# High and low parts side by side in DRAM for the attention loads of an encoder block

**Profiler page.** The page is one execution under the profiler, slowest core; times in us unless marked ns, Lnnn a source line. Parts: engine busy times, 40 slices in busy tenths (PEclk is TensorE's granted clock), DMA queues, the critical chain, the costliest instruction groups (busy, mean ns, idle before and its releaser), DMA issues. The chain is left out here.

```text
span 2632.8 us, 37087 instructions
## 1 busy us (share of the span) xinstructions
PE 2344.1 (89%) x12238; PEld 1992.3 (76%) x12239; DVE 1279.1 (49%) x1939; ACT 1021.5 (39%) x1761; POOL 835.9 (32%) x795
## 2 busy tenths in 40 slices
PE   3899999899998789985899999369999999999990
PEld 2688887788886678885899999358888888888870
DVE  7201122100000667775633333666866757798775
ACT  4211111111111667774322221045655646676653
POOL 4255665520000011111322231133533435364441
PEclk9999999999999899997999999679999999999995
DMA  4145657632211877754744442377977979899977
GB/s 150 59 144 160 192 191 209 177 118 72 72 64 60 224 196 183 184 130 112 230 151 146 146 144 93 130 235 253 343 243 228 313 224 332 256 376 328 314 261 271
DMA packets 233537, 507.63 MB, mean 193 GB/s; under 512 B 25200, under 2 KB 91120, under 8 KB 232304
## 3 DMA queue, kind: packets, MB, share of 16 engines
q1 hardware_dynamic: 160128, 340.77, 39.0%
q0 software_dynamic: 32032, 93.35, 14.5%
q10 hardware_dynamic: 41296, 72.50, 7.7%
HBM read 385.08 MB, written 121.44 MB: 192 GB/s over the span
## 5 line engine op out<-in xcount | busy, mean ns | idle before, releaser
L408 DVE TENSOR_TENSOR pj_w_lo<-pj_w_raw,pj_w_hi 128x1024 fp32r<-128x1024 f32 x38 | 53.6, 1413 | 615.3 <-ACT pj_w_hi L300 615.1
L300 ACT ACTIVATE pj_w_hi<-pj_w_raw 128x1024 fp32r<-128x1024 f32 x38 | 40.2, 1060 | 587.1 <-PE pj_bank L459 517.7
L459 PE MATMUL pj_bank<-pj_hT_hi,pj_w_hi 128*128 128x512 f32 x960 | 258.7, 392 | 10.1 <-DVE pj_f_lo L425 6.6
L459 PE MATMUL pj_bank<-pj_hT_lo,pj_w_hi 128*128 128x512 f32 x960 | 258.5, 391 | 0.0
L459 PE MATMUL pj_bank<-pj_hT_hi,pj_w_lo 128*128 128x512 f32 x960 | 257.8, 391 | 0.0
L1920 POOL TENSOR_TENSOR ex_wd_lo<-weights_raw_d,ex_wd_hi 128x1024 fp32r<-128x1024 f32 x64 | 191.5, 3014 | 131.4 <-ACT ex_wd_hi L1948 131.4
L459 PEld LDWEIGHTS pj_bank<-pj_hT_hi,pj_w_hi 128*128 128x128 f32 x960 | 181.1, 189 | 48.3 <-issue 7.0
L459 PEld LDWEIGHTS pj_bank<-pj_hT_lo,pj_w_hi 128*128 128x128 f32 x960 | 181.4, 189 | 37.9
L459 PEld LDWEIGHTS pj_bank<-pj_hT_hi,pj_w_lo 128*128 128x128 f32 x960 | 181.4, 189 | 37.7
L2002 DVE TENSOR_TENSOR ex_wd_lo<-weights_raw_d,ex_wd_hi 128x1024 fp32r<-128x1024 f32 x64 | 163.8, 2598 | 11.1 <-ACT ex_wd_hi L1948 11.0
L1511 PE MATMUL mg_y_ps<-mg_aT_hi,mg_w_hi 128*128 128x256 f32 x512 | 149.1, 291 | 13.7 <-DVE mg_gated L1422 6.9
(11 more groups left out here) (277 smaller groups left out, 5713.4 us busy)
## 6 DMA issues: line engine op xcount, KB each, us to landing
weights_raw_g<-in_w_exp_gate_dram SPq DMA_DIRECT2D x128, 512.0 KB, 6.1
weights_raw_u<-in_w_exp_up_dram SPq DMA_DIRECT2D x128, 512.0 KB, 8.9
weights_raw_d<-in_w_exp_down_dram SPq DMA_DIRECT2D x128, 512.0 KB, 6.7
pj_w_raw<-in_w_feat_dram SPq DMA_DIRECT2D x38, 512.0 KB, 4.7
scratch_gates<-pj_f_hi ACTq DMA_DIRECT2D x32, 512.0 KB, 5.0
mg_g_in<-scratch_gates SPq DMA_DIRECT2D x128, 128.0 KB, 3.2
pj_x_in<-in_x_dram SPq DMA_DIRECT2D x16, 512.0 KB, 3.5
scratch_qk<-pj_f_hi ACTq DMA_DIRECT2D x16, 512.0 KB, 5.0
```

The costliest lines, as they stand in the source:

```text
L300: act.activation(w_hi[n % 2][:], w_raw[n % 2][:], ACT.Copy).then_inc(whi_done, 1)
L408: dve.tensor_tensor(w_lo[n % 2][:], w_raw[n % 2][:], w_hi[n % 2][:], ALU.subtract).then_inc(wlo_done, 1)
L459: last = pe.matmul(eight[4 * p + b][:], w[p][:, k * P:(k + 1) * P], h[:, k, b * NB:(b + 1) * NB], start=(k == 0 and n == 0), stop=(k == KD ...
```

**Starting point.**

| what | before |
|---|---|
| median of 3 runs | 2640.75 us (2631.76 to 2641.11) |
| the profiled execution's own time | 2634.54 us |
| its span in the profile | 2632.8 us |
| TensorE busy | 2344.1 us (89%) |
| VectorE, ScalarE, GpSimd busy | 1279.1, 1021.5, 835.9 us |
| granted TensorE clock, mean | 0.955 |
| bytes moved by DMA | 507.63 MB in 233537 packets |
| read from DRAM, written | 385.08 MB, 121.44 MB |

**Reference program.**

```python
h = rmsnorm(x, norm_mix)                       # 2048 tokens, 1024 features
qa, ka, va, qb, kb, vb = split(h @ w_in)       # A: 8 query, 2 key/value heads of 64; B: 8 heads of 64
qa, ka = rope(qa), rope(ka)
ya = windowed_attention_with_sinks(qa, ka, va) @ w_o_a    # own chunk of 64 and the one before
yb = chunked_attention(qb, kb, vb, rel_bias) @ w_o_b      # own chunk and 8 before, softmax(q k / 8 + bias)
gates = sigmoid(h @ w_branch_gate + b_branch_gate)
x = x + (gates[0] * ya + gates[1] * yb) @ w_out
x = x + hierarchical_moe(rmsnorm(x, norm_ffn))            # 32 experts, two for each token
out = rmsnorm(x, norm_final)
```

**Patch.**

`qk` now holds for each feature row its high part and then its low part; `q_swap` is a new scratch tensor with the queries' parts in the other order, which the projection fills with a second store of each query buffer. `rot_q` and `rot_k` are laid out in the same way (`rot_k` in both orders, by four stores of a chunk where there were two). A stack of 128 rows then has high and low rows alternating, and is one load. The two matmuls become stack times stack and swapped stack times stack.

```diff
 def stores_from(s, low):
-    return 16 * sum(per[kind] for kind in KINDS[:s])
+    queries = min(max(s - A_TILES, 0), QK_TILES // 2)
+    return 16 * (sum(per[kind] for kind in KINDS[:s]) + queries)
...
-                                    rot_q[part, head // 4, :, c * (NB // CHUNK):(c + 1) * (NB // CHUNK), head % 4, :],
+                                    rot_q[head // 4, :, part, c * (NB // CHUNK):(c + 1) * (NB // CHUNK), head % 4, :],
...
-                            pool.dma_start(rot_k[part, :, cols], turned[:].bitcast(F32)).then_inc(ro_stored, 16)
-                    stores = 4 if r < ROPE_TILES - 1 else 2
-
-                    pool.wait_ge(ro_stored, (c + 1) * (stores * 16) + r * (SEQ // NB) * 64)
+                            for order in range(2):
+                                pool.dma_start(rot_k[order, :, part ^ order, cols], turned[:].bitcast(F32)).then_inc(ro_stored, 16)
+
+                    pool.wait_ge(ro_stored, (c + 1) * 64 + r * (SEQ // NB) * 64)
...
-                            act.dma_start(qk[low, s - A_TILES, :, cols], buffer[half][:].bitcast(F32)).then_inc(stored[half], 16)
+                            act.dma_start(qk[s - A_TILES, :, low, cols], buffer[half][:].bitcast(F32)).then_inc(stored[half], 16)
+                            if s - A_TILES < QK_TILES // 2:
+                                act.dma_start(q_swap[s - A_TILES, :, 1 - low, cols], buffer[half][:].bitcast(F32)
+                                              ).then_inc(stored[half], 16)
...
-                sp.dma_start(k_st[p][:DH, cols].bitcast(F32), qk[0, k, rows, cols]).then_inc(landed, 16)
-                sp.dma_start(k_st[p][DH:, cols].bitcast(F32), qk[1, k, rows, cols]).then_inc(landed, 16)
-                for part, both in enumerate((q_hi, q_lo)):
-                    for low in range(2):
-                        sp.dma_start(both[p][low * DH:(low + 1) * DH, cols].bitcast(F32), qk[part, q, rows, cols]
-                                     ).then_inc(landed, 16)
+                for stacked, src in ((k_st, qk[k, rows]), (q_st, qk[q, rows]), (q_sw, q_swap[q, rows])):
+                    sp.dma_start(stacked[p][:, cols].bitcast(F32), src.rearrange("d a n -> (d a) n")[:, cols]
+                                 ).then_inc(landed, 16)
...
-                for part, keys in enumerate((ak_hi, ak_lo)):
-                    for low in range(2):
-                        sp.dma_start(keys[low * DH:(low + 1) * DH, padded_cols].bitcast(F32), rot_k[part, rows, cols]
-                                     ).then_inc(ak_in[c], 16)
+                for order, keys in enumerate((ak_st, ak_sw)):
+                    sp.dma_start(keys[:, padded_cols].bitcast(F32),
+                                 rot_k[order, rows].rearrange("d a n -> (d a) n")[:, cols]).then_inc(ak_in[c], 16)
...
-                for part in range(2):
-                    sp.dma_start(aq_st[seg % 2][part * DH:(part + 1) * DH, :, :].bitcast(F32),
-                                 rot_q[part, g, :, first:first + SEG_WINDOWS, :, :].rearrange("d w h q -> d w (h q)")
-                                 ).then_inc(aq_in[seg % 2], 16)
+                sp.dma_start(aq_st[seg % 2][:].bitcast(F32).rearrange("p w n -> p (w n)"),
+                             rot_q[g].rearrange("d a w h q -> (d a) (w h q)")[:, first * Q_HEADS * CHUNK:
+                                                                             (first + SEG_WINDOWS) * Q_HEADS * CHUNK]
+                             ).then_inc(aq_in[seg % 2], 16)
...
-                    pe.matmul(s_ps[:, c:c + w], q_hi[hd % 2][:, tok], k_st[hd % 2][:, keys], start=True, stop=False)
-                    last = pe.matmul(s_ps[:, c:c + w], q_lo[hd % 2][:, tok], k_st[hd % 2][:, keys], start=False, stop=True)
+                    pe.matmul(s_ps[:, c:c + w], q_st[hd % 2][:, tok], k_st[hd % 2][:, keys], start=True, stop=False)
+                    last = pe.matmul(s_ps[:, c:c + w], q_sw[hd % 2][:, tok], k_st[hd % 2][:, keys], start=False, stop=True)
...
-    rot_q = scratch("rot_q", (2, KV_HEADS, DH, WINDOWS, Q_HEADS, CHUNK))
-    rot_k = scratch("rot_k", (2, P, SEQ))
-    qk = scratch("qk", (2, QK_TILES, P, SEQ))
+    rot_q = scratch("rot_q", (KV_HEADS, DH, 2, WINDOWS, Q_HEADS, CHUNK))
+    rot_k = scratch("rot_k", (2, P, 2, SEQ))
+    qk = scratch("qk", (QK_TILES, P, 2, SEQ))
+    q_swap = scratch("q_swap", (QK_TILES // 2, P, 2, SEQ))
```

More of the change, by code:

```diff
@@ L147, in stores_from, with project @@
     per = {PLAIN: 0 if low else 1, SPLIT: 1, TOKENS: 2, GATE: 0 if low else 1}
-    return 16 * sum(per[kind] for kind in KINDS[:s])
-def project(nc, x, norm_mix, w_feat, gate_bias, rope_cos, rope_sin, ident, feat, rot_q, rot_k, qk, v_b, gates):
+    queries = min(max(s - A_TILES, 0), QK_TILES // 2)
+    return 16 * (sum(per[kind] for kind in KINDS[:s]) + queries)
+def project(nc, x, norm_mix, w_feat, gate_bias, rope_cos, rope_sin, ident, feat, rot_q, rot_k, qk, q_swap, v_b, gates):
     with Stage(nc, "pj") as st:
@@ L562, in a_step, with attend @@
     return A_BASE.get(u - phase)
-def attend(nc, qk, v_b, band, feat, rot_q, rot_k, sinks, ident, attT, sums):
+def attend(nc, qk, q_swap, v_b, band, feat, rot_q, rot_k, sinks, ident, attT, sums):
     with Stage(nc, "at") as st:
         k_st = [st.sb(f"k_st{p}", [P, SEQ], F32R) for p in range(2)]
-        q_hi = [st.sb(f"q_hi{p}", [P, SEQ], F32R) for p in range(2)]
-        q_lo = [st.sb(f"q_lo{p}", [P, SEQ], F32R) for p in range(2)]
+        q_st = [st.sb(f"q_st{p}", [P, SEQ], F32R) for p in range(2)]
+        q_sw = [st.sb(f"q_sw{p}", [P, SEQ], F32R) for p in range(2)]
         v_st = [st.sb(f"v_st{p}", [P, NT, 2, DH], F32R) for p in range(2)]
@@ L587, in attend @@
         av_raw = st.sb("av_raw", [P, CHUNK + SEQ])
-        ak_hi = st.sb("ak_hi", [P, CHUNK + SEQ], F32R)
-        ak_lo = st.sb("ak_lo", [P, CHUNK + SEQ], F32R)
+        ak_st = st.sb("ak_st", [P, CHUNK + SEQ], F32R)
+        ak_sw = st.sb("ak_sw", [P, CHUNK + SEQ], F32R)
         av_st = st.sb("av_st", [P, WINDOWS, KV_HEADS, V_COLS], F32R)
@@ L636, in attend @@
         block = st.block()
-        QK_LOADS = 6
+        QK_LOADS = 3
         K_COLS = SEQ // K_PARTS
@@ L749, in _ @@
             pool.memset(av_raw[:, :CHUNK], 0.0).then_inc(padded, 1)
-            pool.memset(ak_hi[:, :CHUNK].bitcast(F32), 0.0).then_inc(padded, 1)
-            pool.memset(ak_lo[:, :CHUNK].bitcast(F32), 0.0).then_inc(padded, 1)
+            pool.memset(ak_st[:, :CHUNK].bitcast(F32), 0.0).then_inc(padded, 1)
+            pool.memset(ak_sw[:, :CHUNK].bitcast(F32), 0.0).then_inc(padded, 1)
             pool.memset(av_st[:, :, :, DH:DH + 2].bitcast(F32), 1.0).then_inc(padded, 1)
@@ L1037, in a_scores @@
                 if s % GROUP_STEPS % 4 == 0:
-                    pe.wait_ge(ak_in[s % GROUP_STEPS // 4], 64 * (g + 1))
+                    pe.wait_ge(ak_in[s % GROUP_STEPS // 4], 32 * (g + 1))
                 if s % SEG_STEPS == 0:
-                    pe.wait_ge(aq_in[seg % 2], 32 * (seg // 2 + 1))
+                    pe.wait_ge(aq_in[seg % 2], 16 * (seg // 2 + 1))
                 if s > 0:
@@ L1048, in a_scores @@
                     out, q = ax_ps[:, i * P:(i + 1) * P], aq_st[seg % 2][:, s % SEG_STEPS * 2 + i // 2, rows]
-                    pe.matmul(out, q, ak_hi[:, keys], start=True, stop=False)
-                    last = pe.matmul(out, q, ak_lo[:, keys], start=False, stop=True)
+                    pe.matmul(out, q, ak_st[:, keys], start=True, stop=False)
+                    last = pe.matmul(out, q, ak_sw[:, keys], start=False, stop=True)
                 last.then_inc(a_scored, 1)
@@ L2293, in encoder_block @@
     x2, h2 = scratch("x2", (SEQ + P, D)), scratch("h2", (SEQ, D))
-    project(nc, x, norm_mix, w_feat, gate_bias, rope_cos, rope_sin, ident, feat, rot_q, rot_k, qk, v_b, gates)
-    attend(nc, qk, v_b, band, feat, rot_q, rot_k, sinks, ident, attT, sums)
+    project(nc, x, norm_mix, w_feat, gate_bias, rope_cos, rope_sin, ident, feat, rot_q, rot_k, qk, q_swap, v_b, gates)
+    attend(nc, qk, q_swap, v_b, band, feat, rot_q, rot_k, sinks, ident, attT, sums)
     with Stage(nc, "routes") as st:
```

**Estimate beforehand.** It took TensorE as the projection's limit and, in attention, expected load changes to shorten only the first wait. From 2640.75 us it took 2 to 3 us (first load 2, output stores at most 1), giving 2638 us, between 2629 and 2648.

**After the run.** New time over old: 0.9937, so faster.

The changed kernel took 2620.99 us (median of 4 runs, 2617.73 to 2622.97), the kernel before 2638.21 us in the same comparison. The ratio is 0.9937 with a 95% interval of 0.9924 to 0.9950: faster by 17 us. A second comparison, on another occasion, gave 2621.20 us against 2636.87 us, ratio 0.9943 (0.9927 to 0.9958).

A forecast was written before the change was run, and what follows sets the result against it.

The forecast's parts named there:

- The projection carries the extra stores without a wait of TensorE: Projection: sixteen more 512 KB query stores add 8.4 MB, DMA share rises from 0.59 to about 0.90, no wait on TensorE.
- The first load gets 2 us shorter: Start of attention stage: three issues take about 1.9 us where six took 3.7; wait falls from 9.9 to about 8 us.
- The same bytes at 246 GB/s, so 6.4 us for the first load whatever its shape: First attention load: unchanged 1.57 MB at 194/0.79 = 246 GB/s need 6.4 us.
- Fuller or fewer transfers shorten only the first wait, since the scores matmul waits for a load only once: Attention stage: scores matmul waits for a load once, 16.7 us at the start; later loads are issued a head ahead.
- a microsecond at most: Attention stage: fewer issues may also free the output stores a little, gaining at most a microsecond.
- A DMA share of 0.79 while TensorE is busy for 89 of 100 us, so the loads hold nothing up later on: Attention stage: DMA share 0.79 at 194 GB/s, TensorE busy 89.0 of 100 us; only the first wait can shorten.

**Why the prediction was wrong.**

The prediction was 2638 us, between 2629 and 2648, and no change that matters; the measured time was 2621 us, outside the range and faster by 0.6%. The main cause of the outcome: a load of 64 rows into one half of the partitions moves a 4096-byte packet in 252 ns at the median, a load over all partitions in 159 ns. In a burst of loads at the start of a head, with the DMA share at 1.00, they moved 259 GB/s before and 341 GB/s after. Before the change the stores of the attention output landed so late behind these bursts that ScalarE had to wait three times (6.2 us) for one of its four output buffers, and TensorE idled behind it; after the change it never waits. Cutting the changed kernel's loads into lower and upper halves again gave the old time back (2633.38 us, ratio 0.999), cutting them into even and odd partitions kept most of the gain (2623.87 us, 0.9956), and giving the kernel before eight output buffers with its slow loads untouched made it 9.7 us faster by itself (2625.06 us, 0.9966). The slow loads are shown as the cause by the pair of halves and even and odd, which have equally many issues and differ by 9.5 us. In the change as it was made the halved number of issues helps the same stores as well: for the buffer that ScalarE waited for first, it brought the store 5.2 us earlier.

- *The projection carries the extra stores without a wait of TensorE.* Right. The share rose to 0.84 at 289 GB/s where about 0.90 was forecast from 183 GB/s at 0.59, and TensorE stayed busy for 25.00 of 25 us. With five twelfths of the projection's matmuls done, after the last of the extra query stores (315 us), the two kernels stand at 377.8 and 377.7 us.
- *The first load gets 2 us shorter.* Right, and in the way given: three issues in 1.4 us for six in 3.7 us, and 2.2 us off the first wait in both traces of the changed kernel.
- *The same bytes at 246 GB/s, so 6.4 us for the first load whatever its shape.* Right for the first load: from the end of its issues to the first matmul it was 6.2 us before and 6.3 us after. Wrong for the later bursts. The rate was taken from the share of busy DMA engines (194 GB/s at 0.79), as if a busy engine always moved the same bytes. How much it moved depended on the loads: 259 against 341 GB/s with all of them busy.
- *Fuller or fewer transfers shorten only the first wait, since the scores matmul waits for a load only once.* This is the step that failed. It asked who waits for the loads and stopped there. The loads share the DMA engines with the output stores, and a store is waited for too: by ScalarE, three times, 2.3 us at the longest. The prediction had the stores down for "a microsecond at most" through fewer issues. Inside the stage the change was worth 8.5 us of the 14.7 us between the traces: the waits of 6.2 us and about 2.6 us less time lost at the lower clock. Even and odd loads, as many as before the change, had this gain as well (335.7 us from first to last score, against 337.2 in the changed kernel and 345.7 before), so faster packets are enough for it. Fewer issues moved the stores too, by more than the prediction had thought (one store was issued 2.3 us after the copy in place of 7.5 us); whether they alone would have ended the waits, no run shows.
- *A DMA share of 0.79 while TensorE is busy for 89 of 100 us, so the loads hold nothing up later on.* The share was a mean over 100 us. In 22 us of it, in a burst of loads, the share was 1.00.

The Trainium skill bears on the failed step: "SBUF — State Buffer", section "Door 1: The DMA port swizzle (why `[64,N]` ≈ `[32,N]`)", says that partitions 0 to 63 reach 8 of the 16 DMA ports, 64 to 127 the other 8, and all 128 reach every port. The measurements agree in direction: loads to either half are slow and loads to the even or the odd partitions are not. The size here is 252 against 159 ns, and no run shows the ports themselves.

What stays open is the size beyond the two mechanisms. The first wait and the attention stage give 2.2 + 8.5 = 10.7 us, and the measured differences are 17.2 and 15.7 us. Two traces of the changed kernel have the attention stage begin at 847.2 and 848.8 us, but with eight output buffers added, and the projection the same, it begins at 851.2 us, and in the two kernels with cut loads, the projection again the same, at 852.3 and 852.4 us; the three traces with the old projection have 850.6 to 851.4 us. So 2 to 3.6 us of the lead come before any load of the changed shape, and the traces don't bind them to the change. They arise in the sixth of the projection's matmuls that starts at about 378 us, where ScalarE waits for its stores of branch B's values. It takes 142.4 and 143.6 us in the two traces of the changed kernel, but 145.9 to 148.4 us in the three others with the same projection and 145.9 to 146.8 us in the three with the old one. No run tried the extra stores alone.

**What to carry to other kernels.**

Load a stack of 128 rows as one transfer with its 128 rows outermost, and lay it out in DRAM so that this is possible; loads confined to one half of the partitions tied up the DMA engines for longer with the same bytes (59.4% against 49.7% of the stretch), and an outer dimension of two was far worse. When the shape of a transfer changes, look for every wait on any transfer that shares the engines, stores above all, and in windows of the burst rather than in the mean. On a queue that carries both, count the issues that stand ahead of a store: in the kernel before 7.5 us passed between a copy and the issue of its store. A buffer that waits for a chain of two stores can be made deeper: four more buffers gave the kernel before 9.7 us without touching a load.

**What the runs showed of the hardware.**

The packets of loads to partitions 0 to 63 or 64 to 127 took 249 to 254 ns at the median, those of loads of as many rows to every second partition 159 ns. With loads whose source has an outermost dimension of two the DMA share was 0.13 at 52 to 53 GB/s in the two windows shown, and the kernel took 3129.5 us.

A short stall can be followed by a spell of the lower clock. After TensorE's idle time of 3.62 us before 938.16 us, the kernel before shows this window, with TensorE busy again nearly all the time:

```profile
938.00:949.00 11.00, 10.78 (x74) 10.39 (x74) 6.97 (x16) 7.01 (x20) 1.65 (x2) 0.84 0.40 76
949.00:953.00 4.00, 3.30 (x26) 3.20 (x27) 3.55 (x9) 2.46 (x6) 0.82 (x1) 1.00 0.15 29
```

A mean of 0.84 over 11 us is 3.5 us at 1.2 GHz (0.16 / 0.5 x 11) and the rest at 2.4 GHz; at half speed they cost about 1.8 us. With the stall of ScalarE, 2.33 us, that makes 4.1 us, and the kernel fell back by 4.0 us in the comparison by tiles. Not every stall is followed by such a spell: idle times of TensorE of 1.95 and 2.32 us before 885.7 and 892.0 us in the same trace are not. And the spells don't need a late store: the one at 1191.4 us follows 1.43 us of idle time, and those at 1003.0 and 1071.2 us in the changed kernel, which waits for no store, follow 1.62 and 1.25 us. Two traces of this stage can so differ by some us through the clock alone, as the changed kernel with four and with eight output buffers did by 3 us.
